# Fewer zero products per event in routing and at sub-layer boundaries, and an earlier split of the last gated values of a dense feed-forward

**Trace summary.** One profiled execution on the slowest core, in us unless ns is written; L12 is line 12 of the kernel. 1 busy time (PEld: TensorE's weight loads), 2 busy tenths in 40 slices (PEclk: granted clock), 3 DMA queues, 4 the chain that ended last, 5 costly groups with the idle time before them and its releaser, 6 DMA issues. The chain is left out here.

```text
span 1816.6 us, 25840 instructions
## 1 busy us (share of the span) xinstructions
PE 1710.5 (94%) x9974; PEld 1381.1 (76%) x9974; DVE 1372.2 (76%) x1235; ACT 1091.6 (60%) x1082; POOL 50.7 (3%) x100
## 2 busy tenths in 40 slices
PE   4999999899999889998989999999999999999996
PEld 2999999699999776666767676767777666788784
DVE  5666766676777587497798879896977888888885
ACT  1444545543333454577766777676867768767674
POOL 2000000000110000000000000000000000000000
PEclk9999999999999999989999999999999998999998
DMA  9966655277887250299789889998999899999993
GB/s 309 353 224 205 209 200 195 70 254 279 282 311 256 99 163 1 93 346 371 278 304 343 319 314 361 348 363 315 361 344 352 300 342 353 374 355 337 365 344 101
DMA packets 245324, 503.84 MB, mean 277 GB/s; under 512 B 11328, under 2 KB 83168, under 8 KB 245216
## 3 DMA queue, kind: packets, MB, share of 16 engines
q1 hardware_dynamic: 230480, 458.78, 70.6%
q0 software_dynamic: 12032, 43.00, 6.5%
q10 hardware_dynamic: 2704, 0.60, 0.2%
HBM read 501.29 MB, written 1.05 MB: 277 GB/s over the span
## 5 line engine op out<-in xcount | busy, mean ns | idle before, releaser
L1453 DVE TENSOR_TENSOR wlo<-raw,whi 128x2048 fp32r<-128x2048 f32 x428 | 968.0, 2287 | 255.7 <-ACT whi L570 250.4
L570 ACT ACTIVATE whi<-raw 128x2048 fp32r<-128x2048 f32 x428 | 806.9, 1910 | 211.8 <-PE ps L921 85.5
L1274 PE MATMUL ps<-whi,ahi 128*128 128x512 f32 x896 | 299.4, 411 | 15.1 <-ACT whi L570 8.5
L1278 PE MATMUL ps<-wlo,ahi 128*64 128x512 f32 (+1 forms) x896 | 262.1, 400 | 15.7 <-DVE wlo L1453 15.7
L917 PE MATMUL ps<-ahi,whi 128*128 128x256 f32 x832 | 238.8, 287 | 1.7 <-DVE alo L1512 1.7
L921 PE MATMUL ps<-alo,whi 128*128 128x256 f32 x832 | 236.1, 284 | 0.0
L924 PE MATMUL ps<-ahi,wlo 128*128 128x256 f32 x832 | 236.0, 284 | 0.0
L1274 PEld LDWEIGHTS ps<-whi,ahi 128*128 128x128 f32 x896 | 167.0, 192 | 61.3 <-issue 24.9
L1278 PEld LDWEIGHTS ps<-wlo,ahi 128*64 128x64 f32 (+1 forms) x896 | 138.3, 157 | 90.0 <-DVE wlo L1453 27.3
L917 PEld LDWEIGHTS ps<-ahi,whi 128*128 128x128 f32 x832 | 159.8, 192 | 4.9 <-issue 3.5
L921 PEld LDWEIGHTS ps<-alo,whi 128*128 128x128 f32 x832 | 159.9, 192 | 0.3
(11 more groups left out here) (237 smaller groups left out, 2115.1 us busy)
## 6 DMA issues: line engine op xcount, KB each, us to landing
raw<-l_exp_w_gate SPq DMA_DIRECT2D x112, 1024.0 KB, 6.9
raw<-l_exp_w_up SPq DMA_DIRECT2D x112, 1024.0 KB, 7.8
raw<-l_exp_w_down SPq DMA_DIRECT2D x112, 1024.0 KB, 7.0
raw<-l_w_in SPq DMA_DIRECT2D x42, 1024.0 KB, 5.2
mraw<-mod_w POOLq DMA_DIRECT2D x80, 512.0 KB, 5.5
raw<-l_ffn_w_gate SPq DMA_DIRECT2D x14, 1024.0 KB, 5.1
raw<-l_ffn_w_up SPq DMA_DIRECT2D x14, 1024.0 KB, 7.0
raw<-l_ffn_w_down SPq DMA_DIRECT2D x14, 1024.0 KB, 5.9
```

The lines of the kernel that those rows point to most:

```text
L570: act.activation(whi[s % SPL][:, :], raw[s % RAW][:, :], ACT.Copy).then_inc(hi_done, 1)
L1274: ins = pe.matmul(dst, stat, whi[s % SPL][:, a:a + BANK], start=start, stop=False, skip_group_check=True)
L1278: ins = pe.matmul(dst, stat, wlo[s % SPL][:, a:a + BANK], start=False, stop=stop, skip_group_check=True)
L1453: dve.tensor_tensor(wlo[s % SPL][:, :], raw[s % RAW][:, :], whi[s % SPL][:, :].bitcast(F32), ALU.subtract).then_inc(lo_done, 1)
```

**Old kernel.**

| | before |
|---|---|
| time, median of 3 runs (lowest, highest) | 1815.74 us (1814.39, 1816.79) |
| profiled execution, its own time | 1818.37 us |
| span of that execution | 1816.6 us |
| TensorE (PE) busy, share of the span | 1710.5 us, 94% |
| VectorE (DVE) busy | 1372.2 us, 76% |
| ScalarE (ACT) busy | 1091.6 us, 60% |
| zero products (line 989) | 200, median 379 ns |
| mean granted TensorE clock | 0.98 |

**Reference program.**

```python
D_MODEL = 1024; SEQ = 256; D_FF = 3584; N_EXPERTS = 8; TOP_K = 2

def swiglu(h, w_gate, w_up, w_down):
    return (jax.nn.silu(h @ w_gate) * (h @ w_up)) @ w_down

def moe_swiglu(h, router_w, w_gate, w_up, w_down):
    logits = (h @ router_w).astype(jnp.float32)
    top_val, top_idx = lax.top_k(logits, TOP_K)
    top_w = jax.nn.softmax(top_val, axis=-1)
    gates = jnp.sum(jax.nn.one_hot(top_idx, N_EXPERTS) * top_w[..., None], axis=-2)
    y = jnp.zeros_like(h)
    for e in range(N_EXPERTS):
        y = y + gates[..., e:e + 1] * swiglu(h, w_gate[e], w_up[e], w_down[e])
    return y

for i in range(DEPTH):
    mod = c_act @ mod_w[i] + mod_b[i]
    sh_a, sc_a, g_a, sh_f, sc_f, g_f = jnp.split(mod, N_MOD, axis=-1)
    y = mixers[i % N_MIXERS](modulate(x, norm_g[i, 0], sh_a, sc_a))   # dilated / grouped-query attention
    x = x + g_a[:, None, :] * rms_norm(y, norm_g[i, 1])
    y = channel_mixers[i % 2](modulate(x, norm_g[i, 2], sh_f, sc_f))  # swiglu / moe_swiglu
    x = x + g_f[:, None, :] * rms_norm(y, norm_g[i, 3])
```

**Patch.** The burst of zero products after each event of a boundary becomes 3 (it was 4) for six events and 1 for the last two. In routing, while the experts are chosen, the bursts of 3 stay for three of six events. Behind the choice one burst of 2 replaces two of 3, and after the gather two bursts of 4 become three bursts of 2, the first tied to the gather itself (`gath`). In the last step of the dense feed-forward ScalarE makes `hhi` before the `whi` of the step's third weight tile, and VectorE makes `hlo` before its `wlo`.

```diff
# ScalarE
-            def dense_step(f, s, rr):
+            def dense_step(f, s, rr, tiles=3):
                 dense_high(f - 1, s + 6 * rr)
                 silu(f, s + 1 + 6 * rr)
-                high(s + SPL, rr)
-                high(s + 1 + SPL, rr)
-                high(s + 2 + SPL, rr)
+                for j in range(tiles):
+                    high(s + j + SPL, rr)
...
-            dense_step(NHALF - 1, M_FFN + 3 * NHALF - 4, 0)
+            dense_step(NHALF - 1, M_FFN + 3 * NHALF - 4, 0, 2)
             dense_high(NHALF - 1, M_IN1 - 1)
+            high(M_IN1 - 2 + SPL)
             gate_row(1)
# TensorE
                 idle_products(6, ((sq_done, 2 * c + 1), (sq_done, 2 * c + 2), (rs_done, 2 * c + 2),
-                                  (post_t, 2 * sub + 1), (post_t, 2 * sub + 2), (x_new, 2 * sub + 1),
-                                  (x_new, 2 * sub + 2), (sq_done, 2 * c + 3)))
+                                  (post_t, 2 * sub + 1), (post_t, 2 * sub + 2), (x_new, 2 * sub + 1)), 3)
+                idle_products(6, ((x_new, 2 * sub + 2), (sq_done, 2 * c + 3)), 1)
...
-            idle_products(1, [(route, n) for n in (1, 3, 5, 7, 9, 11)], 3)
+            idle_products(1, [(route, n) for n in (1, 5, 9)], 3)
             pe.wait_ge(route, R_CHOSEN)
...
-            idle_products(1, ((route, R_DIFF + 1), (route, R_DIFF + 2)), 3)
+            idle_products(1, ((route, R_DIFF + 1),), 2)
             gather(0, 4)
             pe.wait_ge(fold_done, 1)
-            idle_products(1, ((xg_done, 1), (ghi_done, 1)))
+            idle_products(1, ((gath, 1), (xg_done, 1), (ghi_done, 1)), 2)
# VectorE
-            def dense_step(f, s, rr, V=None, between=()):
+            def dense_step(f, s, rr, V=None, between=(), last=False):
                 low(s + SPL, rr)
                 hidden_low(f - 1, hsb)
...
                 low(s + 1 + SPL, rr)
                 for k in between[2:4]:
                     mod_tile(V, k)
+                if last:
+                    hidden_low(f, hsb)
                 low(s + 2 + SPL, rr)
...
-            dense_step(NHALF - 1, M_FFN + 3 * NHALF - 4, 0)
-            hidden_low(NHALF - 1, hsb)
+            dense_step(NHALF - 1, M_FFN + 3 * NHALF - 4, 0, last=True)
```

**Forecast.** TensorE was taken to bound the kernel nearly everywhere (94% busy). Gains of 6, 4.2 and 3.3 us sum to 13.5 us, less 3 us for the clock: 1815.7 - 10.5, about 1805 us, range 1800.5 to 1811.5.

**After the run.** The edit hardly moved the run time (-0.30%).

| | before | after |
|---|---|---|
| time, median of 21 runs each (lowest, highest) | 1817.10 us (1814.39, 1821.08) | 1812.63 us (1809.21, 1815.88) |
| ratio after / before, 95% interval | | 0.9970 (0.9964 to 0.9976) |
| profiled execution, its own time | 1818.37 us | 1810.71 us |
| its span | 1816.6 us | 1809.0 us |
| zero products (line 989) | 200 | 149 |

A forecast was written before the change was run, and what follows sets the result against it.

The forecast's parts named there:

- Dense end: Last down tile of the dense feed-forward: starts 3.0 us earlier, and full instead of half clock returns 3 us; together 6 us.
- Boundaries: At three boundaries, 20 instead of 32 zero products let what follows start about 1.4 us earlier each; 4.2 us.
- Routing and the bursts around the gather: Nine instead of 18 products during the choice give 1.8 us, shorter bursts around the gather 1.5 us; together 3.3 us.
- The clock: With fewer products, half-clock work at one or more places costs 1.5 to 3 us each; 3 us taken off.
- the way to the other side: Clock falls behind each boundary, in router's products and gather, about 3 us each; dense gain only 3 us; about 1818 us.

**Why the prediction was half right: the gains came, the clock took more than twice what was set aside.**

The prediction was 1805 us (1800.5 to 1811.5); measured were 1812.63 us, 5.4 us faster than before where 10.5 were forecast. The main cause of the smaller gain is TensorE's clock, for which too little was taken off. The change brought 14.1 us by the start times in the two traces (13.5 were forecast), and 7.3 us of it went back because four stretches of real work, which had run at a granted clock of 1.00 (2.4 GHz), came to 0.58 to 0.72, partly at 1.2 GHz. The prediction took off 3 us. That leaves 6.8 us in this pair of traces, one execution of each kernel; over 21 executions of each it is 5.4 us (4.4 to 6.5).

- Dense end, forecast 6.0 us (3.0 from an earlier start of the last down tile, 3 from running it at full clock): right. It began 3.2 us earlier against the work ahead of it and took 5.7 us instead of 8.4, 5.95 us in all. With this part alone the kernel was 4.5 us faster (2.5 to 6.6), so it is nearly the whole gain of the change. The clock's half of it is not the same in every execution: with the old order of the splits and only the bursts shortened, the tile lost 1.5 us to the clock, not 2.7, behind the same wait.
- Boundaries, forecast 1.4 us at each of three, 4.2 together: right in mechanism, measured 1.14 to 1.27, 3.7 together. TensorE no longer works off zero products when the normalised half is there.
- Routing and the bursts around the gather, forecast 3.3 us: sized too low. The bursts gave 1.9, 0.7 and 1.9 us, 4.5 together.
- The clock, forecast 3 us off: this step failed, in size. The first projection of layer 1 lost 1.2 us, the router's products 1.4, the gather 2.6 and the first expert tiles 2.05. The mechanism was named, also as the way to the other side (five places at 3 us each: behind each boundary, in the router's products, in the gather), but the sum, at 1.5 to 3 us a place, took one or two places as the likely case when four were hit, one of them, the first expert tiles, not named. Behind the first boundary the clock stayed at 1.00. The trace before held a warning: behind boundaries and routing, where zero products had kept TensorE busy, real work ran at 1.00, and at the dense end, where none stood, it ran at 0.50 for 6 us after a wait of 3 us.
- With the shorter bursts alone the time did not change (ratio 1.0002, 0.9991 to 1.0014), and all four stretches were at 0.50 to 0.86. That is the direct test: in its trace the shorter queues brought 7.7 us and the four stretches gave 7.2 us back. It is no accident of one trace: the mean granted clock averages 0.980 over 26 executions before, 0.975 over 12 with the shorter bursts alone and 0.977 over 21 with the whole change, but 0.9805 over 10 with the dense part alone. As an estimate, 0.0048 less over a span of 1817 us is worth 8.7 us at full clock, an upper figure, as time in which TensorE waits or runs zero products is in it.
- Placing zero products where TensorE waits anyway took the projection back to 1.00 in all three kernels that had them (in the traces of the five without them it was at 1.00 once and at 0.50 to 0.76 four times), and the whole change with them was 8.0 us faster than before (5.1 to 10.7) where without them it was 5.4 (4.4 to 6.5). With 18 instead of 9 products during the choice the gather had 1.00 as well, and the gain was 9.3 us (6.7 to 12.0), near the forecast. The intervals of these gains overlap, so their order is not shown. The traces do show the gather at 1.00 in all five kernels with 18 products and at 0.58 to 0.64 in all three with 9.

The Trainium skill, page "TensorE: Matmul & The Clock Gate", section "What's actually happening", says that a hardware monitor sets the clock by how busy the array has lately been, and that its window is free-running, so that the point of a change differs from run to run. The traces agree with both: fewer products during the choice of the experts brought a lower clock in the gather (0.58 to 0.64 against 1.00), and three kernels with the same instructions up to the router ran its products at 0.73, 1.00 and 0.73. So one trace does not pin a loss at one place to the change: with the dense part alone, and all zero products of before, the first projection was at 0.72 in the one trace taken. The sum of the losses is shown over many executions, by the mean clock; how often each place is slow stays open, and so does the router's clock, which the added products did not reliably raise.

That the gain was lost in the expert phase instead, which takes over half the time, is not borne out: from the tenth group of its products to the end it took 1030.7 us before and 1029.75 after, with 1028.3 to 1034.0 over the traces of all eight kernels. The spans of the profiled pair differ by 7.6 us and the medians by 4.5 because single executions scatter: the profiled one took 1818.37 us before, above its median of 1817.10, and 1810.71 after, below its median of 1812.63.

**What to carry to other kernels.**

Before thinning out products that only keep TensorE's clock up, list the stretches of real work behind each burst and price each at half clock, all of them at once: here 9 fewer products during the choice of the experts cost the gather of 3.7 us another 2.6 us. Cut the products that stand ahead of ready data and put others into waits that stay, where eight of them cost nothing and the work behind kept 2.4 GHz. An earlier operand that closes a wait ahead of a full tile can pay twice, by the wait (3.2 us) and by the clock (2.7 us in the trace before; with the same wait another trace lost 1.5).

**What the runs showed of the hardware.**

A clock that is up at the start of a stretch can fall while TensorE is busy without a break. The gather of the kernel after in three parts, by busy time:

```profile
748.45:750.50 2.05, 2.05 (x14) 2.05 (x15) 2.05 (x1) 0.00 (x0) 0.00 (x0) 0.76 0.00 0
750.50:752.50 2.00, 2.00 (x12) 2.00 (x11) 0.23 (x2) 0.00 (x0) 0.00 (x0) 0.50 0.23 49
752.50:754.76 2.26, 2.11 (x10) 1.95 (x11) 0.00 (x0) 0.11 (x1) 0.00 (x0) 0.50 1.00 413
```

With a single fall, a mean of 0.76 over 2.05 us is 1.1 us at 1.00 and the rest at 0.50. In all three kernels with nine products during the choice the gather began at 1.00 and was at half clock after its first 1.1 to 1.6 us; in the five kernels with 18 it stayed up for all its 3.7 to 3.9 us. Two of these kernels differ in nothing but these nine products, so what had run during the choice, 2 us and more before the gather, showed only later, inside the work behind it.

The router's 32 products of 128x8 show the same. In the kernel before they ran at 1.00, and most of the zero products behind them at 0.52 on average:

```profile
750.50:753.80 3.30, 3.30 (x9) 1.18 (x8) 1.37 (x8) 0.20 (x1) 0.00 (x0) 0.52 0.03 5
```

In four of the eight traces the router's products were at 0.69 to 0.74 and in one at 0.56; in the kernel after the fall lies within them, from 1.00 in their first 1.8 us to 0.50 in their last 1.6. At equal instructions they ran at 0.73 or at 1.00, which moves their end by 1.1 us.
